# The opening of a macaron layer: the first pair's first operand multiplied without its norm, four PSUM banks scaled by the norm instead

**Profiler page.** The page is one execution under the profiler, slowest core; times in us unless marked ns, Lnnn a source line. Parts: engine busy times, 40 slices in busy tenths (PEclk is TensorE's granted clock), DMA queues, the critical chain, the costliest instruction groups (busy, mean ns, idle before and its releaser), DMA issues.

```text
span 1683.5 us, 25083 instructions
## 1 busy us (share of the span) xinstructions
PE 1673.8 (99%) x8399; PEld 1373.1 (82%) x8399; DVE 1112.9 (66%) x1574; ACT 726.7 (43%) x1378; POOL 562.5 (33%) x471
## 2 busy tenths in 40 slices
PE   9999999999999999999999999999999999999999
PEld 7888888888888889888766787888888888888887
DVE  7965555555488688458888935985555555569664
ACT  6433333333344465333378723443333333334442
POOL 0544445554130134012267422355444444310000
PEclk9999999999999999999999999999999999999999
DMA  7342222233774432220100223133333222584434
GB/s 215 81 144 94 100 100 93 99 107 114 258 265 145 162 95 88 63 81 20 38 2 2 64 75 137 39 106 107 120 112 110 93 93 106 188 283 148 144 100 163
DMA packets 101790, 191.73 MB, mean 114 GB/s; under 512 B 11539, under 2 KB 14068, under 8 KB 101708
## 3 DMA queue, kind: packets, MB, share of 16 engines
q1 hardware_dynamic: 100624, 188.50, 32.7%
q0 software_dynamic: 848, 2.10, 1.0%
q10 hardware_dynamic: 236, 0.06, 0.0%
HBM read 139.76 MB, written 50.86 MB: 113 GB/s over the span
## 4 chain that ended last, share of the span: by engine, by line
PE 97%; ACT 1%; DVE 1%; DMA 1%; issue 0%; SPq 0%; ACTq 0%; DVEq 0%
PE ps L57 30%; PE ps L59 30%; PE ps L58 30%; PE ps L1856 1%; PE ps L1763 1%; PE ps L1893 1%; PE ps L1841 1%; PE ps L1753 1%; DMA xT<-in_x 1%; ACT Pg L1969 0%; DVE A_T L2088 0%; PE ps L1908 0%; PE ps L1809 0%; PE ps L1879 0%; ACT glu L2004 0%
## 5 line engine op out<-in xcount | busy, mean ns | idle before, releaser
L521 DVE TENSOR_TENSOR ring<-w_raw,ring 128x512 fp32r<-128x512 f32 x240 | 238.0, 1007 | 219.8 <-ACT ring L516 219.5
L57 PE MATMUL ps<-hiT,ring 128*128 128x512 f32 x672 | 261.5, 389 | 0.4 <-issue 0.4
L59 PE MATMUL ps<-hiT,ring 128*128 128x512 f32 x672 | 261.4, 389 | 0.0
L58 PE MATMUL ps<-loT,ring 128*128 128x512 f32 x640 | 249.0, 389 | 0.0
L57 PE MATMUL ps<-down_ring 128*128 128x512 f32 x616 | 239.6, 389 | 0.0
L58 PE MATMUL ps<-down_ring 128*128 128x512 f32 x616 | 239.6, 389 | 0.0
L59 PE MATMUL ps<-down_ring 128*128 128x512 f32 x616 | 239.6, 389 | 0.0
L57 PE MATMUL ps<-hiB,ring 128*128 128x512 f32 x576 | 224.8, 390 | 0.3 <-DVE loB L386 0.3
L59 PE MATMUL ps<-hiB,ring 128*128 128x512 f32 x576 | 224.1, 389 | 0.0
L516 ACT ACTIVATE ring<-w_raw 128x512 fp32r<-128x512 f32 x240 | 150.5, 628 | 169.8 <-PE ps L59 162.1
L895 ACT ACTIVATE down_ring<-down_raw 128x512 fp32r<-128x512 f32 x176 | 108.6, 629 | 223.2 <-DMA down_raw<-act_dram 180.1
(11 more groups left out here) (298 smaller groups left out, 3014.6 us busy)
## 6 DMA issues: line engine op xcount, KB each, us to landing
down_raw<-act_dram SPq DMA_DIRECT2D x154, 256.0 KB, 2.6
w_raw<-in_w_gate SPq DMA_DIRECT2D x88, 256.0 KB, 3.1
w_raw<-in_w_up SPq DMA_DIRECT2D x88, 256.0 KB, 3.2
act_dram<-actT SPq DMA_DIRECT2D x88, 256.0 KB, 2.0
act_dram<-act SPq DMA_DIRECT2D x66, 256.0 KB, 2.0
wd<-in_w_down SPq DMA_DIRECT2D x44, 256.0 KB, 4.8
wd_mirrored<-in_w_down SPq DMA_DIRECT2D x33, 256.0 KB, 4.4
p_raw<-in_w_proj SPq DMA_DIRECT2D x15, 512.0 KB, 3.6
```

The costliest lines, as they stand in the source:

```text
L57: nc.tensor.matmul(out, w_hi, x_hi, start=first, stop=False, skip_group_check=resumed)
L58: nc.tensor.matmul(out, w_hi, x_lo, start=False, stop=False, skip_group_check=resumed)
L59: return nc.tensor.matmul(out, w_lo, x_hi, start=False, stop=last, skip_group_check=resumed)
L521: nc.vector.tensor_tensor(ring[:, e % RING, 1, :], op_source(e), ring[:, e % RING, 0, :].bitcast(F32), ALU.subtract).then_inc(op_ready, 1)
```

**Starting point.**

- median of 3 runs: 1685.18 us (1684.99 to 1685.77)
- profiled execution, own time: 1685.31 us
- its span: 1683.5 us
- TensorE busy: 1673.8 us (99%)
- VectorE busy: 1112.9 us (66%)
- ScalarE busy: 726.7 us (43%)
- GpSimd busy: 562.5 us (33%)
- chain of waits that ended last: TensorE 97%, DMA 1%, ScalarE 1%, VectorE 1%
- TensorE's waits from 15 to 120 us, summed: 0.7 us, all of it before 22.4 us
- VectorE busy from 28 to 52 us: 23.8 of 24 us
- granted TensorE clock, each stretch from 0 to 120 us: 1.00

**Task.**

```python
def rmsnorm(x, g):
    x32 = x.astype(jnp.float32)
    y = x32 * lax.rsqrt(jnp.mean(x32 * x32, axis=-1, keepdims=True) + EPS)
    return (y * g.astype(jnp.float32)).astype(x.dtype)

def swiglu(x, w_gate, w_up, w_down):
    return (jax.nn.silu(x @ w_gate) * (x @ w_up)) @ w_down

x = x + 0.5 * swiglu(rmsnorm(x, ffn1_norm[l]), ffn1_w_gate[l], ffn1_w_up[l], ffn1_w_down[l])
# then a mixer of three attention groups, and a second half-step swiglu, which end the layer
```

**Modification.** The order of the loads of the opening is altered: one quarter of the first token half, the two weights "11", the other three quarters, the weights "21" and "12", the second token half, the weights "22". The first part is multiplied by the gain alone while it is rounded; the first four units' banks are multiplied in place by the norm after their B11 products. A normed B11 (`B11n`) is made afterwards for the later pairs. ScalarE computes the squares behind these roundings, and TensorE's filler matmuls of the opening are gone.

```diff
+        def first_hi(act, m):
+            act.wait_ge(x_landed[m // 2], 16)
+            nc.scalar.activation(part_hi_of(0, "B11", m), part(xT, m, 0), ACT.Copy,
+                                 scale=gains[:, 0, m:m + 1]).then_inc(part_hi, 1)
+        def first_lo(dve, m):
+            dve.wait_ge(part_hi, part_count(0, "B11", m))
+            nc.vector.scalar_tensor_tensor(out=part_lo_of(0, "B11", m), in0=part(xT, m, 0), scalar=gains[:, 0, m:m + 1],
+                                           in1=part_hi_of(0, "B11", m).bitcast(F32), op0=ALU.mult, op1=ALU.subtract
+                                           ).then_inc(part_ready, 1)
+        def first_scale(dve, u):
+            bank = ps[:, pair_bank(0, u // 2, u % 2), :]
+            dve.wait_ge(prod_done, u + 1)
+            nc.vector.tensor_tensor(bank, bank, rstd[:, 0:HALF], ALU.mult).then_inc(first_scaled, 1)
...
# head_tensor, TensorE, f == 0
-                    pe.wait_ge(x_squared, 2 * KT)
-                    for m in range(3, KT):
-                        mm = tok_sum(1, m, False, m == KT - 1)
-                    mm.then_inc(norm_summed, 1)
+                    tok_sums(pe, 0)
+                    units = units[2:]
+                if f == 0 and r == "B21":
+                    for k in range(KK):
+                        pe.wait_ge(part_ready, part_count(f, r, k))
+                        kc = slice(k * P, (k + 1) * P)
+                        for u in units[:2]:
+                            pe.wait_ge(op_ready, b.head_op + u + 1)
+                            pe.wait_ge(first_scaled, u - 4 + 1)
+                            mm = split_product(nc, ps[:, pair_bank(h, 0, u - 4), :], unit_slot(u)[:, 0, kc],
+                                               unit_slot(u)[:, 1, kc], part_hi_of(f, r, k), part_lo_of(f, r, k),
+                                               False, k == KK - 1, True)
...
+                        if k == 1:
+                            tok_sums(pe, 1)
+                    rstd_rows(pe, 1)
                     units = units[2:]
...
+                        if f == 0 and r == "B11" and u == 2 and k == 2:
+                            rstd_rows(pe, 0)
                     mm.then_inc(prod_done, 1)
-                    if f == 0 and r == "B11" and u == 2:
-                        rstd_rows(pe, 1)
...
# head_scalar and head_vector
             hi("B22")
+            if f == 0:
+                hi("B11n")
...
             lo("B22")
+            if f == 0:
+                for j in range(KK):
+                    prep_norm(dve, f, 0, j)
             sums(sum_t1)
+            if f == 0:
+                lo("B11n")
             head_gated(dve, f, 0, 0, G11, act11)
...
# loads
-            x_sync(sp, 0)
+            x_sync(sp, 0, (0,))
             for x in range(2):
                 load_w(sp, 0, x, "11", 0)
-            sp.dma_start(ident[:], ident_in).then_inc(rel_bias_landed, 16)
-            x_sync(sp, 1)
-            for q in ("21", "12", "22"):
+            x_sync(sp, 0, (1, 2, 3))
+            for q in ("21", "12"):
                 for x in range(2):
                     load_w(sp, 0, x, q, 0)
+            x_sync(sp, 1)
+            for x in range(2):
+                load_w(sp, 0, x, "22", 0)
...
# ScalarE
+            act.wait_ge(gains_landed, 16)
+            first_hi(act, 0)
+            ops(0, 0, 1)
+            for m in range(1, KK):
+                first_hi(act, m)
             for m in range(KT):
                 square(m, 0)
-            ops(0, 0)
+            ops(0, 2, 3)
             tok_root(act, 0)
-            ops(0, 1)
-            for m in range(3):
-                square(m, 1)
-            split_hi(act, 0, "B11", 0)
-            for j in range(1, KK):
-                split_hi(act, 0, "B11", j)
-                square(2 + j, 1)
-            for m in range(6, KT):
-                square(m, 1)
-            rstd_copy(act, 0)
-            ops(0, 2, 3)
             act.wait_ge(bias_row_summed, 1)
...
+            ops(0, 4, 5)
+            rstd_copy(act, 0)
+            for j in range(2):
+                split_hi(act, 0, "B21", j)
+            for m in range(KT):
+                square(m, 1)
+            for j in range(2, KK):
+                split_hi(act, 0, "B21", j)
+            ops(0, 6, 7)
             tok_root(act, 1)
-            ops(0, 4, 5)
-            hi(0, "B21")
-            ops(0, 6, 7)
             rstd_copy(act, 1)
...
# VectorE
-                    for m in range(KK):
-                        prep_scale(dve, f, m)
+                    first_lo(dve, 0)
+                    ops(0, 1)
+                    for m in range(1, KK):
+                        first_lo(dve, m)
+                    ops(2, 3)
                     tok_recip(dve, 0)
-                    ops(0, 1)
-                    for j in range(KK):
-                        prep_norm(dve, f, 0, j)
-                        if j:
-                            split_lo(dve, f, "B11", j - 1)
-                    split_lo(dve, f, "B11", KK - 1)
-                    ops(2, 3)
+                    ops(4, 5)
+                    for j in range(0, KK, 2):
+                        prep_norm(dve, f, 0, KK + j)
+                        prep_norm(dve, f, 0, KK + j + 1)
+                        for i in (j, j + 1):
+                            if j == 0:
+                                first_scale(dve, i)
+                            split_lo(dve, f, "B21", i)
+                    first_scale(dve, 2)
+                    first_scale(dve, 3)
+                    ops(6, 7)
+                    tok_recip(dve, 1)
+                    return
```

More of the change, by code:

```diff
@@ L46 @@
 HEAD_PARTS = ("B11", "B21", "B12", "B22", "T1", "T2", "T3", "T4")
+SPLIT_ORDER = (HEAD_PARTS[:4] + ("B11n",) + HEAD_PARTS[4:], HEAD_PARTS)
 UNITS = [(q, x) for q in ("11", "21", "12", "22") for x in range(2)]
@@ L123, in build @@
             his[f]["B12"], los[f]["B12"] = his[f][("T4", "T2")[f]], his[f]["T3"]
+        his[0]["B11n"], los[0]["B11n"] = his[0]["B11"], los[0]["B11"]
         raws[1]["T1"] = place(112 * KB, ("rawT1_first", [P, KK, HALF], F32))[0]
@@ L222, in build @@
         masks_landed, span_built, spans_stored = sem("masks_landed"), sem("span_built"), sem("spans_stored")
-        x_squared, x_scaled, x_normed = [sem(n) for n in "x_squared x_scaled x_normed".split()]
+        x_squared, first_scaled, x_normed = [sem(n) for n in "x_squared first_scaled x_normed".split()]
         rstd_step = sem("rstd_step")
@@ L260, in __init__ @@
                 self.pair = f * PAIRS
-                self.part = f * len(HEAD_PARTS) * KK
+                self.part = f * len(SPLIT_ORDER[0]) * KK
                 later = PAIRS - 1
@@ L297, in part_count @@
         def part_count(f, r, j):
-            return Base(f).part + HEAD_PARTS.index(r) * KK + j + 1
+            return Base(f).part + SPLIT_ORDER[f].index(r) * KK + j + 1
         def scaled_x(f, m, h):
@@ L310, in x_in_place @@
                 dve.wait_ge(gla_lo_ready, 4)
[L312 to L315, removed]
         def x_normed_count(f, h, m):
-            return f * 2 * KT + h * KT + m + 1
+            if f:
+                return 2 * KT + h * KT + m + 1
+            return (3 * KK + m if h == 0 and m < KK else m - KK if h == 0 else KK + m) + 1
@@ new lines, in x_normed_all @@
+        def x_normed_all(f):
+            return 2 * KT * (f + 1)
+        def first_hi(act, m):
[7 more added lines that the diff above has]
+                                           ).then_inc(part_ready, 1)
@@ L320, in prep_norm @@
+        def first_scale(dve, u):
+            bank = ps[:, pair_bank(0, u // 2, u % 2), :]
+            dve.wait_ge(prod_done, u + 1)
+            nc.vector.tensor_tensor(bank, bank, rstd[:, 0:HALF], ALU.mult).then_inc(first_scaled, 1)
         def prep_norm(dve, f, h, m):
             at, by = scaled_x(f, m, h), rstd[:, h * HALF:(h + 1) * HALF]
[L323 to L327, removed]
-                dve.wait_ge(rstd_ready, NHALF * 2 * f + h + 1)
@@ L329, in prep_norm @@
[L329 to L336, removed]
+            if m == (KK if f == 0 and h == 0 else 0):
+                dve.wait_ge(rstd_ready, NHALF * 2 * f + h + 1)
@@ L338, in sum_t1 @@
+            x_in_place(dve, f, h, m)
+            nc.vector.scalar_tensor_tensor(out=at, in0=part(xT, m, h), scalar=gains[:, 2 * f, m:m + 1], in1=by,
+                                           op0=ALU.mult, op1=ALU.mult).then_inc(x_normed, 1)
         def sum_t1(dve, f, j):
             dve.wait_ge(x_normed, x_normed_count(f, 1, j))
+            dve.wait_ge(x_normed, x_normed_count(f, 0, j))
             nc.vector.tensor_tensor(part_raw(f, "T2", j), part_raw(f, "T3", j), part_raw(f, "T1", j), ALU.subtract
@@ L366, in part_source @@
         def part_source(f, r, j):
-            return part_raw(f, {"B11": "T1", "B21": "T4", "B12": "T3", "T1": "T2", "T2": "B22"}.get(r, r), j)
+            return part_raw(f, {"B11": "T1", "B11n": "T1", "B21": "T4", "B12": "T3", "T1": "T2", "T2": "B22"}.get(r, r), j)
```

(40 more changed lines are left out.)

**Estimate beforehand.** TensorE was taken to bound the kernel, VectorE as second limit. 2.7 us won early against 2.5 to 3.5 us lost between 70 and 92 us gave 1685.0 us, range 1681.3 to 1688.8.

**Effect.** Run time went up by 0.68%.

The changed kernel takes 1697.26 us (median of 6 runs, 1695.47 to 1697.45), the kernel before 1685.36 us (median of 6, 1684.99 to 1686.15): ratio 1.0068, 95% interval 1.0055 to 1.0081. It is 11.9 us slower.

The account below looks back on a forecast made before the run.

Parts of the forecast that it names:

- slack at P5: First pair's P5: VectorE reaches its operand near 72 instead of 66.3 us, TensorE before at 72.2; TensorE's lead is used up.
- VectorE's extra work: Head's second half: four more norm multiplications (0.7 us each) and four rests of B11n (0.62 each), 5.3 us.
- The microsecond that was to be lost at P4: At P4, 88.5 us before: VectorE's rests of T4 come near 92 instead of 86.5 us; about a microsecond may be lost.
- some 6 us: VectorE's forecast lateness at P5's operand, after its late entry and 5.3 us of extra work: about 72 instead of 66.3 us.
- VectorE's entry into the second half of tokens: Head: VectorE enters near 32 us instead of 30.55 us, because the second norm is late.
- The gain in the opening: First product at about 7 us, 8.5 us removed, about 6 us given back in waits; 2.7 us ahead at B21's end.
- GpSimd as the way to the other side: GpSimd's sums move with VectorE's list and slow it; P5 and P4 stall, 1688.5 us; slower by over 0.2%: chance 0.20.

**Why the prediction was wrong.**

**The main cause.** The changed kernel is 11.9 us slower because VectorE's list of work is 8.54 us late when it reaches the addition that frees the two PSUM banks of P2, and TensorE waits for those banks with the first product of P5: it stands idle for 9.0 us from 72.4 to 81.5 us, where it stood for 0.4 us before, and then runs for some microseconds at half clock (1.5 us lost in the profiled run). These two make the 10.1 us by which the profiled run (1695.47 us, the shortest of six) is longer; what the other runs lose beyond it, 1.5 to 2 us, is not explained. Delaying VectorE in the kernel before, with its opening untouched, so that P5 came 9.2 us late, gave 1696.91 us against the change's 1697.26 us.

**The step that failed: slack at P5.** The prediction let P5 wait only for its operand, the rest that VectorE had ready at 66.3 us, against TensorE's arrival at 72.2 us. It so counted on 6 us of slack, which would take up VectorE's 6 us of lateness, and only the 2.7 us that TensorE was to have won would be lost again. But P5 also needs the banks that hold P2's results, and the addition that empties them stands further down VectorE's list, behind five operand rests (P5's own is the first) and the rests of T3. In the kernel before it ends at 72.83 us and P5 starts at 72.93 us: the slack was nil, and TensorE's 0.43 us of idle time there, put down to "issue" in the timeline, was the sign of it; the table of before misplaces these 0.43 us, ahead of 22.4 us. With eight VectorE instructions (5.1 us) added to the kernel before, P5 started 5.10 us later and the kernel took 1692.56 us. With the additions moved ahead in the changed kernel P5 started at 76.9 instead of 81.5 us, and the time fell to 1693.93 us. Of the 9.0 us wait in the changed kernel about 3.5 us would have come by the prediction's own path, as the operand was ready only at 76.0 us; the other 5.5 us are the bank's.

**VectorE's extra work: right in kind and size.** The prediction gave 5.3 us for the four norm multiplications and the four rests of the normed B11; they cost 5.05 us. Leaving them out of the changed kernel (the later pairs then take that part without its norm) moved P5 by 4.96 us and the time to 1690.83 us. The microsecond that was to be lost at P4 was not: TensorE, itself held up at P5, does not wait there. The sum behind it was loose: 1.45 us of late entry and 5.3 us of work make 6.8 us, and the prediction went on with "some 6 us"; the one place that gave some back was 0.88 us of VectorE's idle time at 57 us.

**VectorE's entry into the second half of tokens: mis-sized.** Forecast near 32 us, measured 35.03 us, against 30.55 us before. The second norm comes late: in the changed kernel ScalarE computes the squares of the second token half behind the first two roundings of B21, and VectorE's last reciprocal, the spreading by TensorE and the copy end at 33.2, 34.4 and 35.0 us. About 1.5 us of the 4.5 us are the opening's half clock: with 15 instead of 10 filler matmuls at the very start that lateness shrank to 2.95 us, and the kernel took 1694.93 us.

**The gain in the opening: mis-sized, and gone.** TensorE was to start at about 7 us and be 2.7 us ahead at the end of B21. It started at 8.70 us: the small bias matmul stands ahead of the first product in its list and started at 7.96 us. What that matmul waited for is not settled: its code waits for three small loads, the timeline names the end of VectorE's second operand rest (7.95 us) for it and the last of those loads for its weights. At the end of B21, forecast near 37 us, TensorE was 0.03 us ahead (39.66 against 39.69 us), and 0.04 us at the end of P2. Between the first product and there the changed kernel spends 6.7 us more on things other than products than before does: 1.5 us at half clock (matmuls 0.43 instead of 0.23 us apart from 9.76 to 13.14 us, after 2.2 us of idle time where the fillers used to be); two sums of squares in the stream of products, 2.0 us each, where before one of 1.3 us stood (2.7 us more); and 1.9 us at the second spreading of the norm (`rstd_rows`), with its wait for the reciprocal. That makes 6.1 us; the rest are steps of about 0.1 us where the products resume.

**The half clock was left out of the sum.** It appears twice, at 10 and at 82 us, each time behind idle time of TensorE. The Trainium skill, "TensorE: Matmul & The Clock Gate", in Part 1 on the clock gate, says that the array's clock is at 1.2 GHz when it has been idle. The second dip agrees: the clock fell while TensorE stood idle for 9.0 us. In the opening 2.2 us of idle time came first, and the clock fell about 1.8 us after TensorE had started again.

**GpSimd as the way to the other side: it moves with VectorE, but adds little.** The strongest counter-case had GpSimd's sums shift with VectorE's list and slow it. They did shift: the four rests of T2 took 1.75 to 1.78 us each under GpSimd's sums, 6.86 us in all against 5.78 us before, where one of the four ran clear of the sums in 0.68 us, but the operand rests behind them took less by about as much, so that the delay was 8.61 us ahead of them and 8.54 us behind. The Trainium skill, "SBUF — State Buffer", in its section on the two separate sides, says that a VectorE operation with two SBUF inputs and a GpSimd operation that reads SBUF hold a shared pair of ports in turn, each for its whole length; that the same instruction takes 0.68 us elsewhere and 1.75 to 1.78 us here agrees.

**What stays open.** With the 15 fillers, the omitted B11 work and the moved additions together the kernel still took 1689.21 us, 3.9 us over before: VectorE, late from its entry and still 4.3 us late at the second pair, then costs 2.1 us at P5 of the second pair, where before had a margin of 0.2 us. How much of this kernel's remaining loss is the entry alone and how much its dips of the clock was not separated, nor was it tried to bring the second norm back to its old time.

**What to carry to other kernels.**

When a second engine runs without gaps beside the one that bounds the kernel, compare not only operands but every result it must take out of a buffer that the bounding engine needs next; the slack is that of the latest of these in its list, and here a gap of 0.43 us that ended 0.10 us behind such a result was the sign that it is nil. An earlier start is worth only what survives until the next place where the other engine's list is met: here 6.8 us at the start were 0.04 us at 72 us, while of 9.5 us of added lateness on the other engine 8.5 us came through. To know the price of such lateness, add idle instructions of the same length to the kernel before: with P5 9.2 us late that gave 11.4 of the 11.9 us, though the change made it 8.5 us late.

**What the runs showed that was not expected.**

- The engine named for the 9.0 us wait is right, the instruction is not: in every profiled run of the changed or delayed kernel with a wait at the first pair's P5, P5 starts 0.09 to 0.10 us behind the end of the bank's addition (76.76 and 76.86 us with it moved, 81.37 and 81.47 us without), and 5.5 us behind its operand in the changed kernel.
- The price of one long wait is more than its length: with P5 made 5.1 us late in the kernel before the time rose by 7.3 us, with P5 9.2 us late by 11.4 us; the clock is low behind the wait, and matmuls start 0.43 us apart.
- 1.4 us of idle time between the fillers and the bias matmul left the clock at 1.00 in one run with 15 fillers; with 1.5 us in another the clock was at 0.50 at 10 to 12 us.
